# Two attention scores moved in among latent-head projections in a diffusion trunk step

**Profile.** One profiled execution on the slowest core, in us unless ns is written; L12 is line 12 of the kernel. 1 busy time (PEld: TensorE's weight loads), 2 busy tenths in 40 slices (PEclk: granted clock), 3 DMA queues, 4 the chain that ended last, 5 costly groups with the idle time before them and its releaser, 6 DMA issues.

```text
span 1112.3 us, 13434 instructions
## 1 busy us (share of the span) xinstructions
PE 1063.9 (96%) x5376; PEld 745.2 (67%) x5376; DVE 519.3 (47%) x1138; ACT 308.6 (28%) x763; POOL 127.2 (11%) x167
## 2 busy tenths in 40 slices
PE   5989999999999999999989999999999999999997
PEld 2445565565655657977989788788955665666786
DVE  5651224975965469576388204400038136453004
ACT  1170112101122356422201114311160366454112
POOL 4000000020300131100042104300000200010001
PEclk9999999998999999999999999999999999999999
DMA  8733544110222200100040222720221200000102
GB/s 255 264 114 114 165 138 152 38 39 1 76 88 75 76 1 1 39 1 1 1 152 15 82 76 80 244 76 29 75 76 52 76 1 0 1 1 1 38 1 95
DMA packets 68421, 78.08 MB, mean 70 GB/s; under 512 B 2699, under 2 KB 64134, under 8 KB 68359
## 3 DMA queue, kind: packets, MB, share of 16 engines
q1 hardware_dynamic: 64258, 68.96, 19.2%
q0 software_dynamic: 2432, 7.53, 2.0%
q10 hardware_dynamic: 1669, 0.72, 0.3%
HBM read 73.70 MB, written 3.51 MB: 69 GB/s over the span
## 4 chain that ended last, share of the span: by engine, by line
PE 84%; DVE 8%; ACT 4%; issue 1%; DMA 1%; POOL 1%; ACTq 0%; POOLq 0%; DVEq 0%
PE ps L1171 78%; PE ps L1324 4%; PE ps L1201 2%; DVE xreg L2149 1%; DVE phase L2157 1%; DMA wring<-in_mod_w 1%; ACT hT L861 1%; DVE xreg L2171 1%; ACT phase L1141 1%; DVE xreg L1878 0%; PE ps L1211 0%; DVE pad L2073 0%; DVE pad L2080 0%; POOL stat L628 0%; DVE phase L2294 0%
## 5 line engine op out<-in xcount | busy, mean ns | idle before, releaser
L1171 PE MATMUL ps<-hT,wring 128*128 128x512 f32 (+2 forms) x1376 | 364.7, 425 | 4.4 <-ACT hT L861 4.4
L1171 PEld LDWEIGHTS ps<-hT,wring 128*128 128x128 f32 x1376 | 205.1, 192 | 157.7 <-issue 153.1
L1171 PE MATMUL ps<-phase 128*128 128x512 f32 (+3 forms) x448 | 138.1, 448 | 10.8 <-DMA phase<-k_pos_p 4.0
L1171 PE MATMUL ps<-wring,mix 128*128 128x256 f32 x640 | 138.6, 379 | 3.5 <-issue 2.7
L1171 PEld LDWEIGHTS ps<-wring,mix 128*128 128x128 f32 x640 | 121.4, 190 | 20.3 <-issue 2.9
L1171 PEld LDWEIGHTS ps<-phase 128*128 128x128 f32 (+1 forms) x448 | 72.8, 195 | 62.4 <-issue 48.7
L1171 PE MATMUL ps<-wring,hT 128*128 128x256 f32 (+1 forms) x480 | 99.5, 370 | 0.0
L1171 PEld LDWEIGHTS ps<-wring,hT 128*128 128x128 f32 x480 | 89.0, 190 | 10.3
L2197 DVE SCALAR_TENSOR_TENSOR phase<-phase,yst 128x1024 f32<-128x1024 f32 x10 | 12.8, 1284 | 122.9 <-POOL yst L628 122.9
L1171 PE MATMUL ps<-xreg,phase 128*128 128x128 f32 (+1 forms) x416 | 53.7, 289 | 6.2 <-DVE xreg L2163 4.9
L1171 PEld LDWEIGHTS ps<-xreg,phase 128*128 128x128 f32 x416 | 48.2, 192 | 10.8 <-DVE xreg L2163 5.8
(11 more groups left out here) (313 smaller groups left out, 1232.9 us busy)
## 6 DMA issues: line engine op xcount, KB each, us to landing
wring<-in_mod_w SPq DMA_DIRECT2D x24, 1024.0 KB, 5.2
wring<-in_even_in_w SPq DMA_DIRECT2D x16, 1024.0 KB, 7.0
wring<-in_odd_in_w SPq DMA_DIRECT2D x9, 1024.0 KB, 5.2
wring<-in_even_out_w SPq DMA_DIRECT2D x4, 1024.0 KB, 7.0
wring<-in_odd_out_w SPq DMA_DIRECT2D x4, 1024.0 KB, 4.8
xreg<-in_x_sample SPq DMA_DIRECT2D x1, 2048.0 KB, 12.5
xreg<-in_x_sample POOLq DMA_DIRECT2D x1, 2048.0 KB, 8.0
out_y_sample<-xreg SPq DMA_DIRECT2D x4, 512.0 KB, 2.6
```

The costliest lines, as they stand in the source:

```text
L1171: return nc.tensor.matmul(o, l, r, start=first, stop=last)
```

**Old kernel.**

| what | value |
|---|---|
| time, median of 3 runs | 1116.32 us (1115.75 to 1116.85) |
| profiled execution: its own time, its span | 1114.29 us, 1112.3 us |
| TensorE busy (matmuls) | 1063.9 us, 96% of the span |
| VectorE, ScalarE busy | 519.3 us (47%), 308.6 us (28%) |
| granted TensorE clock, mean | 0.989 |
| TensorE busy from 884 to 908 us, 908 to 918, 918 to 929, 929 to 940 | 23.92, 9.02, 8.96, 11.00 us |
| products that nothing reads (L1179), from 921.22 us | 10 matmuls, 4.45 us |
| ScalarE's copy of one 128x512 bank (L1101, L1113, L1122) | 0.60 us |
| matmuls of 128x512, first group of the page | mean 425 ns |

**Computes.**

```python
z = h @ p['in_w']
gq, gk, gv, gg, mq, mkv, mpe, mg = split_cols(z, ODD_SPLITS)
q = rms_norm(gq.reshape(B, L, GQA_HEADS, GQA_HEAD_DIM), p['q_norm_g'])
k = rms_norm(gk.reshape(B, L, GQA_KV_HEADS, GQA_HEAD_DIM), p['k_norm_g'])
qm = (rms_norm(mq, p['mq_norm_g']) @ p['mq_up']).reshape(B, L, MLA_HEADS, MLA_NOPE_DIM + MLA_ROPE_DIM)
...
keys_g = jnp.concatenate([axial_rope(k), ck.astype(k.dtype)], axis=1)
...
qm_pe = axial_rope(qm_pe)
kl, vl = mla_expand(ckv, axial_rope(mpe[:, :, None, :])[:, :, 0], p['mkv_up'])
...
s = jnp.einsum('bqhgd,bkhd->bhgqk', qblk, kf) * scale
p = jax.nn.softmax(s, axis=-1)
return jnp.einsum('bhgqk,bkhe->bqhge', p, vf)
...
y = jnp.concatenate([o_g, o_m], axis=-1) @ p['out_w']
```

**Change tried.** Units 0 and 1 (the first two grouped heads) get their five score fills each ahead of `q_nope` and ahead of `k_nope`, and TensorE makes them there. ScalarE takes the exponentials of unit 0 ahead of the fourth `q_nope` copy, those of unit 1 ahead of the fourth `k_nope` copy. VectorE takes unit 0's maxima and scales its probabilities ahead of the rotations of the rotary query part, unit 1's behind them. The five products that nothing reads are gone, and so is the semaphore `cache_out`, which held maxima and exponentials until the prompt's new cache rows were stored. `scores` and `exponentials` are defined further up, their other parts as they were.

```diff
-         ("q_nope", 5), ("q_pe", NT), ("k_nope", 6), ("v_up", NT + 1), ("tr_qpe", NT),
-         ("att", 8 * 11 + 2 * 3 + 4), ("out1", 4 * NT)]
+         ("score0", 5), ("q_nope", 5), ("q_pe", NT), ("score1", 5), ("k_nope", 6), ("v_up", NT + 1), ("tr_qpe", NT),
+         ("att", 8 * 11 + 2 * 3 + 4 - 10), ("out1", 4 * NT)]
...
-def unit_fills(at):
-
-    table = [None] * len(UNITS)
-    order = [("s", 0), ("s", 1)]
+def unit_fills(start):
+
+    at = start["att"]
+    table = [{"s": start["score%d" % u]} if u < 2 else None for u in range(len(UNITS))]
+    order = []
...
             pool.wait_ge(stored, 96)
-            nc.gpsimd.memset(rsum[:, :, :], 0.0).then_inc(cache_out, 1)
...
             for n, dst in ((0, qnT),):
                 for h in range(H):
+                    if h == 3:
+                        exponentials(0)
                     f = start["q_nope"] + h
                     wait_full(act, f)
                     nc.scalar.activation(dst[:, h, 0:LS], bank(f), ACT.Copy).then_inc(free(f), 1)
...
             for h in range(H):
+                if h == 3:
+                    exponentials(1)
                 f = start["k_nope"] + h
                 wait_full(act, f)
                 nc.scalar.activation(knT[:, h, 0:LS], bank(f), ACT.Copy).then_inc(free(f), 1)
...
                 if u >= 2:
                     wait_full(act, units[u - 2]["t"] + (4 if UNITS[u - 2][0] == "sample" else 0))
-                else:
-                    act.wait_ge(cache_out, 1)
...
-            exponentials(0)
-            exponentials(1)
             for u in range(len(UNITS)):
                 take_probT(u)
...
+            wait_drained(pe, start["tr_att"] + 3 * (TS - 1))
+            scores(0)
             for h in range(H):
                 f = start["q_nope"] + h
                 wait_free(pe, f)
...
+            wait_drained(pe, start["tr_att"] + 3 * TP)
+            scores(1)
             for h in range(H):
                 f = start["k_nope"] + h
                 wait_free(pe, f)
...
             def turn_probabilities(u):
                 kind, h0 = UNITS[u]
                 f = units[u]["t"]
-                if u == 0:
-                    keep_busy(f, 5)
                 pe.wait_ge(prob_ready, 4 * u + 4)
...
             pe.wait_ge(wide_zero, 2)
-            scores(0)
-            scores(1)
...
-            for t in range(TS):
-                wait_drained(dve, start["q_pe"] + t)
-                rotate(qpe[:, t, :], 4, ROPE, rope[:, t, 2 * P:2 * P + ROPE],
-                       rope[:, t, 2 * P + ROPE:2 * P + 2 * ROPE]).then_inc(qpe_ready, 1)
-                dve.wait_ge(qpe_ready, t + 1)
...
-            dve.wait_ge(cache_out, 1)
             for u in range(2):
                 maxima(u)
                 normalise(u)
+                if u == 0:
+                    for t in range(TS):
+                        wait_drained(dve, start["q_pe"] + t)
+                        rotate(qpe[:, t, :], 4, ROPE, rope[:, t, 2 * P:2 * P + ROPE],
+                               rope[:, t, 2 * P + ROPE:2 * P + 2 * ROPE]).then_inc(qpe_ready, 1)
+                        dve.wait_ge(qpe_ready, t + 1)
```

More of the change, by code:

```diff
@@ L426, in program @@
         qpe_ready = sem("qpe_ready")
-        cache_out = sem("cache_out")
         wide_zero = sem("wide_zero")
@@ L442, in program @@
         inv_groups, sum_f, key_f = inverse_fills(start)
-        units = unit_fills(start["att"])
+        units = unit_fills(start)
         last_tr = [g["levels"][-1] + 3 * len(g["chains"]) - 1 for g in inv_groups]
@@ L1095, in _, with exponentials @@
                         .then_inc(free(f), 1)
+            def exponentials(u):
+                kind, h = UNITS[u]
+                scale = (P if h < 4 else P + ROPE) ** -0.5
+                f = units[u]["s"]
+                if u >= 2:
+                    wait_full(act, units[u - 2]["t"] + (4 if UNITS[u - 2][0] == "sample" else 0))
+                for g in range(4):
+                    act.wait_ge(max_ready, 4 * u + g + 1)
+                    keys = slice(LS, 640) if kind == "sample" else slice(0, P)
+                    if kind == "sample":
+                        nc.scalar.activation(prob[u % 2][:, g, 0:LS], bank(f + 1 + g), ACT.Exp, scale=scale,
+                                             bias=nmax[:, u % 2, g:g + 1], accum_out=ssum[:, u % 2, 0, g:g + 1])\
+                            .then_inc(free(f + 1 + g), 1)
+                    ins = nc.scalar.activation(prob[u % 2][:, g, keys], bank(f)[:, g * P:g * P + P], ACT.Exp,
+                                               scale=scale, bias=nmax[:, u % 2, g:g + 1],
+                                               accum_out=ssum[:, u % 2, 1, g:g + 1])
+                ins.then_inc(free(f), 1)
             for n, dst in ((0, qnT),):
                 for h in range(H):
+                    if h == 3:
+                        exponentials(0)
                     f = start["q_nope"] + h
@@ L1612, in _, with scores, product @@
             kw = kv_up.rearrange("p (h c) -> p h c", h=H)
+            def scores(u):
+                kind, h0 = UNITS[u]
+                f = units[u]["s"]
+                def product(o, h, q, keys):
+                    if h < 4:
+                        return mm(o, oq[:, h, q], ok[:, h // 2, keys])
+                    mm(o, qnT[:, h - 4, q], knT[:, h - 4, keys], True, False)
+                    return mm(o, qpT[:, h - 4, q], kpT[:, keys], False, True)
+                if kind == "sample":
+                    wait_free(pe, f)
+                    for g in range(4):
+                        ins = product(bank(f)[:, g * P:g * P + P], h0, toks(g), toks(NT))
+                    ins.then_inc(full(f), 1)
+                    for g in range(4):
+                        wait_free(pe, f + 1 + g)
+                        product(bank(f + 1 + g), h0, toks(g), slice(0, LS)).then_inc(full(f + 1 + g), 1)
+                else:
+                    wait_free(pe, f)
+                    for g in range(4):
+                        ins = product(bank(f)[:, g * P:g * P + P], h0 + g, toks(TP), toks(TP))
+                    ins.then_inc(full(f), 1)
+            wait_drained(pe, start["tr_att"] + 3 * (TS - 1))
+            scores(0)
             for h in range(H):
@@ L1654, in _ @@
                 ins.then_inc(full(f), 1)
[L1657 to L1679, removed]
             def turn_probabilities(u):
```

**Effect.** The kernel now needs 0.83% more time.

The changed kernel takes 1125.14 us (median of 4 runs, 1124.46 to 1125.40) against 1116.03 us for the kernel before (4 runs, 1113.99 to 1116.85): a ratio of 1.0083, 95% interval 1.0066 to 1.0101, or 9.1 us more. The profiled executions have spans of 1123.1 and 1112.3 us, 10.8 us apart; 1.7 us of that lie ahead of the changed stretch, which begins at 885.79 instead of 884.08 us behind instructions that the change doesn't touch. They aren't counted as its effect: in the traces of this case, one execution of each kernel, the stretch begins anywhere from 884.08 to 887.64 us. From the beginning of the stretch to the end of unit 0's transposes it is 939.44 - 885.79 = 53.65 us, where it was 928.71 - 884.08 = 44.63 us: 9.0 us more. Behind it nothing differs: 1123.1 - 939.44 = 183.7 us against 1112.3 - 928.71 = 183.6.

The account below looks back on a forecast made before the run. TensorE was taken to bound the stretch: 26.6 + 9.2 + 10.9 + 2.2 = 48.9 us against 44.6, or +4.3 us, and a lower clock adds 3.2. Forecast 1123.8 us, range 1119.0 to 1128.0.

Parts of the forecast that it names:

- The work only moves: TensorE, latent products to unit 0's transposes: the change moves 9.2 us of scores and removes none of it.
- Two waits from the ring of banks: TensorE stands still about 6.1 us ahead of the fourth query product and about 4.8 us at the fourth key product.
- The stretch at full clock: Latent products to unit 0's last transposes: 48.9 us against 44.6, or +4.3 us, as waits grow from 7 to 10.9 us.
- The clock: Behind each of TensorE's two waits, without filler, 1.6 us is lost to a lower clock, adding 3.2 us.
- VectorE in time: In the changed stretch, VectorE's maxima and rotations should be done in time; no size given.
- The filler's removal gives nothing by itself.: The filler lies inside some 7 us of TensorE's waiting for the softmax; removing it alone gains nothing.
- The strongest other side: ScalarE reaches exponentials early, neither wait appears: TensorE needs 38.0 us, not 44.6; kernel about 1109.7 us; faster by over 0.2%: 0.08.

**Why the prediction was right in its direction and its waits, and short on the clock.**

The main cause of the 9.1 us: the early scores take five of the eight PSUM banks, and ScalarE gives the first of them back only after three copies and all of a unit's exponentials, so that TensorE stands still for 6.18 us ahead of the fourth latent query product and for 4.75 us ahead of the fourth key product. About half of the loss is these waits, which replaced about 6.4 us of waiting for the softmax (1.47 and 0.64 us of standing still, the rest filler) with 10.9 us; the other half is the clock, which fell to 0.50 in both, so that the matmuls behind them took 16.60 and 10.87 us instead of the 14.99 and 8.00 us that they took when filler in the waits kept it at 1.00. With the exponentials alone moved ahead of the three copies, the kernel took 1110.69 us instead of 1125.14, with the scores still in their early places and no filler.

Point by point:

- **The work only moves.** The prediction said that 9.2 us of scores are moved and none removed, and that waits and clock decide. That held: behind the stretch from the latent products to unit 0's probability transposes the spans agree to 0.1 us (183.6 and 183.7 us), and within it 4.5 us at full clock, mostly waits, and 4.5 us of slow matmuls make up the 9.0 us.
- **Two waits from the ring of banks.** Forecast as 6.1 and 4.8 us from the copy, the table load and the exponentials; measured 6.18 and 4.75 us, and the chain of waits names exactly these instructions. The 1.28 us table load stands in the first. The Trainium skill, "ScalarE: Activation LUTs", section "What ACT_TABLE_LOAD costs", puts a load at about 1283 ns and a drain of about 1380 ns on top; this trace agrees on the load, but shows no drain: the copy ends at 896.18, the load begins at 896.19 and the first exponential at 897.48 us. By the page's total the first wait would have been 7.6 us (an estimate, 6.18 + 1.38).
- **The stretch at full clock.** Forecast +4.3 us, from waits that grow from 7 to 10.9 us; with filler in both waits, so that the clock stayed at 1.00, the stretch was 4.5 us longer than in the kernel before and the kernel took 1120.86 us, 1.0048 times the kernel before (1.0033 to 1.0063).
- **The clock: the step that was mis-sized.** The prediction put 1.6 us behind each wait, 3.2 in all, from the slow start of twenty matmuls near the kernel's beginning, where the records list a clock of 1.00. Measured: 16.60 - 14.99 = 1.6 us behind the first wait, but 10.87 - 8.00 = 2.9 us behind the second, 4.5 us in all. Of the 9.0 us by which the stretch grew, the forecast had 4.3 + 3.2 = 7.5; 1.3 of the missing 1.5 us are this term, the other 0.2 us lie in the stretch at full clock, where the transposes took 2.4 instead of 2.2 us. That the price fits the first wait is luck: 10.27 us against 20 x 0.425 = 8.5 gives 1.8 and not 1.6 us, and 0.425 us is the mean of a group that mixes three shapes; the next twenty such matmuls, from 30.63 us, took 8.85, which leaves 1.4. The kernel before held a better source, a wait of 4.42 us near 80 us with a low clock on record (its lines stand at the end of this document), which cost 1.95 us; for both waits that would have been 3.9 us. The Trainium skill, "TensorE: Matmul & The Clock Gate", section "HAM oscillation — how this bites in real kernels", describes the like with waits for DMA: a wait between bursts of matmuls lets the clock drop, and the next burst starts at half of it. The trace agrees for these two waits for ScalarE, with 0.50 in the records and 1.6 and 2.9 us of extra time.
- **VectorE in time.** The prediction held its maxima and rotations to be done before ScalarE needs them. They were: in the second place the first scaled maximum was there at 915.9 us, 3.0 us ahead of the first exponential at 918.85, and the fourth at 918.4, 3.5 us ahead of its own at 921.86. Where the exponentials came earlier, VectorE's rotations were what held them up, and left a wait of 1.81 us.
- **"The filler's removal gives nothing by itself."** It brings nothing, but it isn't free: with the five products alone taken out of the kernel before, TensorE's wait was 4.32 us, the clock fell just behind it (it reads 0.71 from 928 to 932 us), and the kernel took 1117.50 us, 0.22% more (0.10% to 0.33%).
- **The strongest other side.** The prediction priced a kernel without either wait at 1109.7 us, on the condition that ScalarE reaches the exponentials early enough. The change didn't meet that condition. The kernel with the exponentials ahead of the three copies all but met it, at 1110.69 us.

**What to carry to other kernels.**

When work is moved forward in a shared ring of PSUM banks, count which later fill needs the first of its banks, and where in the reader's program that bank is given back: the reader must free it before the copies of the fills behind it, not among them. The same early scores cost 9.1 us with ScalarE's exponentials behind three copies, and gained 4.9 us with them ahead of these. By the kernel's code only the first of a unit's five banks waits for all eight exponentials; the other four are given back one after another. Whether another order of the five banks would shorten the waits was not tested. Filler products can go when the wait they cover goes; as long as the waits stayed, those of 6.18, 4.75 and 4.32 us in these experiments cost 1.6, 2.9 and 1.7 us of slow matmuls on top of themselves.

**What had not been expected of the hardware.**

The shorter wait cost more at the restart than the longer one: 2.9 us behind 4.75 us of waiting, 1.6 us behind 6.18 us. In both the clock fell while TensorE stood still, and was back at 1.00 well after it had begun again. What was paid is half of the time that TensorE then worked at half speed. Behind the first wait that was 3.3 us, as much of the slow time lay inside the wait (0.77 in the window from 896 us, 0.50 from 900 us, with TensorE starting at 901.72). Behind the second it was 5.8 us: the clock was full until about a microsecond before TensorE started at 923.07 us (0.76 in the window from 920 us), and the slow time fell on the work (0.50 from 924 us, 0.89 from 928 us).

The length of a wait alone doesn't give its price, and the price isn't fixed for one wait either. A wait of 4.4 us near 80 us stands in all five kernels, ahead of the same sixteen matmuls. In the kernel before (two lines of TensorE's timeline, one of its windows):

```profile
83.23 9.08 PE L1171 MATMUL ps<-hT,wring 128*128 128x512 f32 x16 [4.42 <-ACT hT L861]
93.24 7.13 PE L1171 MATMUL ps<-hT,wring 128*128 128x512 f32 x16
84.00:88.00 4.00, 4.00 (x7) 1.68 (x6) 0.00 (x0) 0.00 (x0) 0.00 (x0) 0.60 0.00 0
```

The sixteen took 9.08 us there, 9.52 in the changed kernel, and 9.25, 9.89 and 9.78 with filler in both waits, with the exponentials moved ahead and with the old filler taken out, against 7.13 for the next sixteen in each: 2.0 to 2.8 us for the same wait. So 1.6 and 2.9 us are what one execution paid; that the second wait always costs more is not shown.
